# Down projection with the hidden tile stationary, final norm on token rows, and four smaller moves, in a streaming-encoder block on eight cores

## The chip, the cores and the metric

The kernel runs on all 8 cores of one Trainium2 chip. Each core computes its own 256 output frames and shares nothing with the others while it runs. The metric is the device time in microseconds of the slowest core, taken as the median of several runs. Engines: PE is TensorE's matmul side and PEld its weight loads, DVE is VectorE, ACT is ScalarE, POOL is GpSimd, SP is SyncE, which issues the DMAs.

## The reference, cut to what matters

```python
D_MODEL = 1024; SEQ = 2048; N_META = 16; N_HEADS = 8; HEAD_DIM = 64; D_FF = 2688

def rmsnorm(x, g):
    return x * lax.rsqrt(jnp.mean(x * x, axis=-1, keepdims=True) + EPS) * g

h = jnp.concatenate([meta, x], axis=1)                      # (1, 2064, 1024)
z = rmsnorm(h, norm1_g) @ w_in                              # q, k, v, forget logits, pool channels
a = forgetting_attention(q, k, v, f_logit)                  # causal softmax with a decay per key
p = multiscale_pool(u, w_pool, pool_scale)
h = h + jnp.concatenate([a, p], axis=-1) @ w_out
up = causal_dwconv(rmsnorm(h, norm2_g) @ w_up, conv_w, conv_b)
gate, val = up[..., :D_FF], up[..., D_FF:]
h = h + (jax.nn.silu(gate) * val) @ w_down
y = rmsnorm(h, normf_g)[:, N_META:]
```

## The kernel before, in words

Activations lie with channels on the 128 partitions and frames along the free axis: 1024 channels are `KT` = 8 tiles. A core owns `SETS` = 2 sets of `SET` = 128 frames (`OWN` = 256), and with a halo of two frames a set is `SN` = 130 and both are `QN` = 260 columns. A product that wants more than the short float of one pass is done in three passes (`PASSES`): each operand is split into a rounded part "hi" (written by ACT) and the rest "lo" (by DVE), and hi·hi, hi·lo and lo·hi are summed in a PSUM bank.

Every engine runs its own program in the order in which the source writes it (blocks `sync`, `gpsimd`, `scalar`, `vector`, `tensor`), and semaphores hold them together. The stages in order of time:

- Queries and pool channels of the own frames, then values of all 2064 frames in eight blocks of 256 (`values(b)`, matmuls L1426). Behind block `b` PE runs `stats(b + 2)` (L1408): it sums the squares of a later block over all channels. ACT squares the eight channel tiles into `x_sq`, DVE adds 4 tiles to 4 and 2 to 2 (`add_squares`, L978), and PE multiplies the two tiles left with a matrix of ones, in full float.
- Keys in five chunks of 416 columns or less (`keys`, `last_keys`, L1380).
- Attention, head by head: `for h in range(HEADS): for n in range(NS)` with `NS` = 17 key tiles. In a slot (h, n) PE computes the scores of the tile (L1536, L1537, and L1477 for the causal mask), weighs the values with a probability of three slots ago (`weigh`, L1546), and runs one or two of the next head's `maxima` (L1493), a rough score whose running maximum DVE keeps (`run_first`, `run_second`; L1033, L1036, L1041). `MAX_HALVES` says in which half slot of head h the 17 maxima of head h+1 stand: `1 + x * 20 // NS`. In slot `TURN_AT` = 12 PE transposes the maximum (L1503), in slot `SPREAD_AT` = 14 it spreads it (L1510). The keys of the next head have to be rounded for this by ACT: `key_hi` (L736) writes five chunks of `K2`, the first of them behind the exponential of slot 16, the others between the first exponentials (L745) of the next head.
- In the last head the sums' reciprocals (DVE, L1063), `spread_sums` (PE, L1520) and `normalise` (DVE, L1068) of the first three pairs of heads are done in slots `INV_AT` = 1, 2, 4; the pool map and the split of the mixed tile `cat` fill other slots (`cat_split`, `cat_lows`, `map_out`; the order is `CAT_ORDER`).
- Output projection (`mix`) and residual, second norm, with squares added one by one.
- Feed-forward with 21 tiles of 128 hidden channels: for each, a gate and a value matmul group (`up_tile`, 24 matmuls of 260 columns each, L1380), scaling, a three-tap convolution, silu and product on DVE and ACT, and two tiles later `down_tile(j)` (L1664). There the weight tile (128 hidden channels by 128 outputs) is loaded into the array and the hidden tile `hid` of 256 frames streams past it: 8 output tiles times 3 passes, 24 matmuls of 256 columns, summed in five banks, `y_ps = bank[3:8]`, over all 21 tiles. DVE splits three weight tiles in a step (L952), SP reloads them.
- Tail. DVE adds the bank sums to `h2` (L1350), ACT squares (L939), POOL adds tile to tile (L636), PE sums over channels with `token_squares` (L1687), ACT takes the root (L942), DVE inverts and makes a diagonal (L1358, L1360), PE spreads it over the partitions (L1701), ACT and DVE multiply by the gain of each channel (L935, L1356), and DVE by the factor (L1372). SP then stores four pieces (L525).

```python
for half in (4, 2): nc.vector.tensor_tensor(xq[:, 0:half, 0:n], xq[:, 0:half, 0:n], xq[:, half:2 * half, 0:n], ALU.add)
for n in range(NS):
    exps(h, n)
    if h + 2 < HEADS and n == NS - 1: key_hi(h + 2, 0)
```

## Time and profile before

| | |
|---|---|
| median of 3 runs | 567.0 us (566.96 to 582.27) |
| the profiled execution | 566.67 us |
| its span, slowest core (7) | 564.9 us |
| spans of the 8 cores | 562.9 to 564.9 us |
| mean granted TensorE clock | 0.991 to 0.993 on all cores |
| PE busy | 541.3 us, 96% of the span |
| DVE, ACT, POOL busy | 403.9, 310.6, 82.9 us |
| DMA | 71.17 MB, mean 126 GB/s |

The span goes from the first to the last instruction of a core; the execution's own time is 1.8 us longer. Busy time of PE is modelled at its ends, so where PE never waits the distance from start to start of its matmuls is what counts. A name in a row is that of the tensor written, an arrow, and the tensors read; numbers of buffers are left out there.

### The profile page before, as it was taken

The page shows a single profiled execution, that of the slowest core. Times are in us where ns is not written, and L with a number is a line of the kernel's source. Part 1 is how long each engine was busy: PE and PEld are TensorE (multiplying, and loading weights), DVE is VectorE, ACT ScalarE, POOL GpSimd, SP SyncE. Part 2 cuts the span into 40 slices and gives each one's busy share as a digit, 9 for nine tenths or more (in the row PEclk, how much of TensorE's full clock was granted, in tenths as well). Part 3 has the DMA queues.
Part 4 walks back from the last instruction along what each step waited for, and adds up shares of the span by engine and source line. Part 5 has one row for each costly group of instructions (what it writes and reads, how often), then busy time and mean ns, then how long its engine had stood idle before and what let it go on. Part 6 is the DMA issues. An engine that isn't in the chain of part 4 may idle for free.

```text
span 564.9 us, 10691 instructions; the slowest of 8 cores (562.9 to 564.9 us)
## 1 busy us (share of the span) xinstructions
PE 541.3 (96%) x4092; PEld 527.7 (93%) x4092; DVE 403.9 (71%) x750; ACT 310.6 (55%) x604; POOL 82.9 (15%) x65
## 2 busy tenths in 40 slices
PE   1999999999999999999999999999999999999994
PEld 1999999999999999988888889999999999999993
DVE  4797566776376545466666665879999999889845
ACT  6665567773766232077878767673445444443533
POOL 1000000001695001054445230000000000000001
PEclk9999999999999999999999999999999999999996
DMA  8943234241253420311321162746677676555302
GB/s 228 333 173 80 87 98 143 82 136 25 83 151 93 119 74 4 91 39 39 93 59 39 39 185 84 202 129 199 193 210 208 205 201 203 187 171 181 99 2 74
DMA packets 29490, 71.17 MB, mean 126 GB/s; under 512 B 2560, under 2 KB 17024, under 8 KB 28800
## 3 DMA queue, kind: packets, MB, share of 16 engines
q1 hardware_dynamic: 29440, 70.49, 43.0%
q8 instruction: 33, 0.54, 0.4%
q14 instruction: 17, 0.14, 0.1%
HBM read 65.20 MB, written 1.05 MB: 117 GB/s over the span
## 4 chain that ended last, share of the span: by engine, by line
PE 93%; DVE 2%; DMA 1%; ACT 1%; issue 1%; POOL 0%; POOLq 0%; SPq 0%; DVEq 0%
PE bank L1380 45%; PE bank L1426 17%; PE bank L1664 10%; PE bank L1546 8%; PE bank L1493 3%; PE bank L1537 3%; PE bank L1536 2%; DMA raw<-in_w_q 1%; PE bank L1408 1%; PE bank L1510 1%; PE bank L1477 1%; ACT K L736 1%; PE bank L1503 0%; DVE first_lo L952 0%; DVE sums L1063 0%
## 5 line engine op out<-in xcount | busy, mean ns | idle before, releaser
L745 ACT ACTIVATE prob<-bank,gate 128x260 f32<-128x260 f32 (+3 forms) x136 | 56.3, 424 | 40.3 <-PE bank L1537 19.0
L1426 PE MATMUL bank<-WV_hi,xT_hi 128*128 128x260 f32 x272 | 78.2, 288 | 0.0
L1426 PE MATMUL bank<-WV_hi,xT_lo 128*128 128x260 f32 x272 | 77.0, 283 | 0.0
L1426 PE MATMUL bank<-WV_lo,xT_hi 128*128 128x260 f32 x272 | 76.7, 282 | 0.0
L1546 PE MATMUL bank<-prob,V 128*65 128x260 f32 (+3 forms) x272 | 68.3, 334 | 0.0
L1380 PE MATMUL bank<-xk_hi,WK_hi 128*128 128x416 f32 (+1 forms) x160 | 56.6, 354 | 0.0
L1380 PE MATMUL bank<-xk_lo,WK_hi 128*128 128x416 f32 (+1 forms) x160 | 55.6, 347 | 0.0
L1380 PE MATMUL bank<-xk_hi,WK_lo 128*128 128x416 f32 (+1 forms) x160 | 55.5, 347 | 0.0
L1426 PEld LDWEIGHTS bank<-WV_hi,xT_hi 128*128 128x128 f32 x272 | 51.2, 188 | 0.2
L1426 PEld LDWEIGHTS bank<-WV_lo,xT_hi 128*128 128x128 f32 x272 | 51.1, 188 | 0.2
L1426 PEld LDWEIGHTS bank<-WV_hi,xT_lo 128*128 128x128 f32 x272 | 51.2, 188 | 0.0
L1493 PE MATMUL bank<-Q,K 128*128 128x260 f32 (+3 forms) x136 | 45.0, 334 | 1.7 <-ACT K L736 1.7
L1536 PE MATMUL bank<-Q,K 128*128 128x260 f32 (+3 forms) x136 | 46.0, 338 | 0.0
L700 ACT ACTIVATE xk_hi<-raw,small 128x416 fp32r<-128x416 f32 (+1 forms) x40 | 24.9, 639 | 34.0 <-PE bank L1380 23.4
L1285 DVE SCALAR_TENSOR_TENSOR cv<-up,small,cv 128x256 f32<-128x256 f32 x84 | 40.6, 485 | 2.9
L968 DVE SCALAR_TENSOR_TENSOR xk_lo<-raw,small,xk_hi 128x416 fp32r<-128x416 f32 (+1 forms) x40 | 27.6, 718 | 17.7 <-ACT xk_hi L700 17.5
L1380 PE MATMUL bank<-xg_hi,slot_a_hi 128*128 128x260 f32 x136 | 38.8, 285 | 0.0
L1380 PE MATMUL bank<-xg_lo,slot_a_hi 128*128 128x260 f32 x136 | 38.5, 283 | 0.0
L1380 PE MATMUL bank<-xg_hi,slot_a_lo 128*128 128x260 f32 x136 | 38.3, 282 | 0.0
L1537 PE MATMUL bank<-Q,K 128*128 128x260 f32 (+3 forms) x136 | 37.9, 279 | 0.0
L573 POOL TENSOR_TENSOR K<-K 64x2064 fp32r<-64x2064 f32 x7 | 32.3, 4617 | 31.9 <-ACT K L736 31.8
L924 ACT ACTIVATE hid_hi<-cv 128x256 fp32r<-128x256 f32 x21 | 8.8, 419 | 50.0 <-DVE cv L1296 50.0
(249 smaller groups left out, 1710.1 us busy)
## 6 DMA issues: line engine op xcount, KB each, us to landing
raw_late<-in_w_gate SPq DMA_DIRECT2D x21, 512.0 KB, 3.3
raw_late<-in_w_value SPq DMA_DIRECT2D x21, 512.0 KB, 4.4
raw_late<-in_w_down SPq DMA_DIRECT2D x21, 512.0 KB, 3.8
x_raw<-in_xb SPq DMA_DIRECT2D x14, 512.0 KB, 5.1
raw<-in_xk SPq DMA_DIRECT2D x32, 208.0 KB, 2.9
K<-K SPq DMA_DIRECT2D x8, 516.0 KB, 4.2
raw_late<-in_w_out SPq DMA_DIRECT2D x5, 512.0 KB, 8.0
raw_first<-in_w_u SPq DMA_DIRECT2D x4, 512.0 KB, 15.8
```

The source lines that it names most:

```text
L573: nc.gpsimd.tensor_tensor(K1[h % 2][rows, :], K32[rows, h // 2, :], K2[h % 2][rows, :].bitcast(F32), ALU.subtract).then_inc(klo_done, 1)
L700: nc.scalar.activation(to.hi[:, 0:n], key_raw(x), ACT.Copy, scale=const("g1", k)).then_inc(xkhi_done, 1)
L745: nc.scalar.activation(prob[s % PROBS][:, c0:QN], score_ps[s % 3][:, c0:QN], ACT.Exp, scale=SCALE, bias=gate[:, n, h:h + 1]).then_inc(exp_ ...
L968: nc.vector.scalar_tensor_tensor(to.lo[:, 0:n], key_raw(x), const("g1", k), to.hi[:, 0:n].bitcast(F32), ALU.mult, ALU.subtract).then_inc(x ...
L1285: nc.vector.scalar_tensor_tensor(sets(to[:, :]), sets(up[w][:, :])[:, :, tap:SET + tap], t[tap], sets(to[:, :]), ALU.mult, ALU.add).then_i ...
L1380: mm = nc.tensor.matmul(dst, w.part(a)[:, w0 + k * P:w0 + (k + 1) * P], moving(b, k), start=first and x == 0 and y == 0, stop=last and x = ...
L1426: mm = nc.tensor.matmul(v_ps[v % 4][:, 0:VH], x.part(a)[:, k, cols], WV.part(c)[:, w0:w0 + VH], start=k == 0 and y == 0, stop=k == KT - 1 ...
L1493: mm = nc.tensor.matmul(ps[:, c0:QN], K2[h % 2][:, k0:k0 + P], Q2[:, h, c0:QN], start=True, stop=True)
L1536: nc.tensor.matmul(ps[:, c0:QN], K2[h % 2][:, k0:k0 + P], Q2[:, h, c0:QN], start=True, stop=False)
L1537: mm = nc.tensor.matmul(ps[:, c0:QN], K1[h % 2][:, k0:k0 + P], Q1[:, h, c0:QN], start=False, stop=True)
L1546: nc.tensor.matmul(o_ps[h % 2][0:VD, c0:QN], V32[:, n, h, :], prob[s % PROBS][:, c0:QN], start=n == 0, stop=True, skip_group_check=True).t ...
L1664: mm = nc.tensor.matmul(part, w.part(a)[:, m * P:(m + 1) * P], hid[j % 2].part(b)[:, :], start=j == 0 and y == 0 and (m % 2 == 0 or m == K ...
```

## The change

1. `down_tile` has its operands turned: the hidden tile of one set (128 hidden channels by 128 frames) is loaded into the array, and 512 columns of `w_down` stream past it. The result has frames on the partitions. Per tile there are 2 sets times 2 halves times 3 passes, 12 matmuls of 512 columns, into four full banks (`y_ps = bank[3:7]`, listed in `Y_BANKS`).
2. `residual()` stands ahead of down tile 0 on PE: 16 matmuls in full float turn `h2` (128 by 128 each) with the identity into the same four banks, so that the sum starts from the residual.
3. The final norm works on frames as rows. ACT squares each bank with a running sum (`square`), DVE adds the two halves' sums, ACT takes the root, DVE the reciprocal. Two banks are multiplied by the gain on DVE and by the factor on ACT (`gains`, `scaled`), two in one DVE instruction (`normed_rows`). The POOL adds, `token_squares`, the diagonal and its matmul are gone.
4. The gain comes as rows, `gf_rows` (128 x 1024, 512 KB), in a new DMA behind that of `x_own`. The output is stored as four pieces of 128 x 512.
5. `add_squares` adds once more (one tile to one) for the parts from 2 on, and `stats` has one matmul there in place of two.
6. ACT's `key_hi(h + 2, 0)` stands ahead of the exponential of slot 16, not behind it, and all maxima stand half a slot later.
7. In the last head the third of the first three normalisations moves from slot 4 to 7, the reciprocals of the second group from slot 0 to 2, `spread_sums(2)` waits for the copy of head 6, and the `cat` split follows in another order.

```diff
-MAX_HALVES = [[x for x in range(NS) if 1 + x * 20 // NS == half] for half in range(2 * NS)]
+MAX_HALVES = [[x for x in range(NS) if 2 + x * 20 // NS == half] for half in range(2 * NS)]
-INV_AT = [1, 2, 4]
+INV_AT = [1, 2, 7]
-CAT_ORDER = [0, 1, 2, 4, 5, 6, 7, 3]
+CAT_ORDER = [0, 1, 4, 2, 5, 6, 7, 3]
+HALF = D // 2
+Y_BANKS = [(t, c) for t in range(SETS) for c in range(2)]
+Y_ORDER = [1, 0, 2, 3]
+def adds(part):
+    return 2 if part < 2 else 3
...
             sp.dma_start(x_own[:, :, :], i_["x_own"]).then_inc(own_landed, 16)
+            sp.dma_start(gf_rows[:, :], i_["gf_rows"]).then_inc(gf_landed, 16)
...
+            for b in Y_ORDER:
+                t, c = Y_BANKS[b]
+                sp.wait_ge(y_normed[b], 1)
+                sp.dma_start(out[:, t, c * HALF:(c + 1) * HALF], y_out[b]).then_inc(y_stored[b], 16)
...
+                    if h + 2 < HEADS and n == NS - 1:
+                        key_hi(h + 2, 0)
                     exps(h, n)
...
-                    if h + 2 < HEADS and n == NS - 1:
-                        key_hi(h + 2, 0)
...
+            def square(b):
+                act.wait_ge(y_done, b + 1)
+                if b:
+                    act.wait_ge(squared_done, b)
+                nc.scalar.activation(squared, y_ps[b][:, :], ACT.Square, accum_out=y_sums[:, b:b + 1])
+            def root(t):
+                act.wait_ge(summed, t + 1)
+                nc.scalar.activation(root_tok[:, t:t + 1], y_sums[:, 2 * t:2 * t + 1], ACT.Sqrt, scale=1.0 / D, bias=eps[:, :])
+            def scaled(b):
+                t, c = Y_BANKS[b]
+                act.wait_ge(y_gained, b)
+                act.wait_ge(rstdf, t + 1)
+                nc.scalar.activation(y_out[b], y_out[b], ACT.Copy, scale=root_tok[:, t:t + 1])
...
-                for step, half in enumerate((4, 2)):
+                for step, half in enumerate((4, 2, 1)[0:adds(part)]):
...
-                    if (h, n) == (HEADS - 1, 0):
+                    if (h, n) == (HEADS - 1, 2):
                         reciprocals(1, 0, RECIPS)
...
+            def gains(b):
+                t, c = Y_BANKS[b]
+                dve.wait_ge(squared_done, b + 1)
+                nc.vector.tensor_tensor(y_out[b], y_ps[b][:, :], gf_rows[:, c * HALF:(c + 1) * HALF], ALU.mult)
+            def normed_rows(b):
+                t, c = Y_BANKS[b]
+                dve.wait_ge(rstdf, t + 1)
+                nc.vector.scalar_tensor_tensor(y_out[b], y_ps[b][:, :], root_tok[:, t:t + 1],
+                                               gf_rows[:, c * HALF:(c + 1) * HALF], ALU.mult, ALU.mult)
...
-                for k in range(2):
-                    mm = nc.tensor.matmul(stat_ps[:, 0:n], ones[:, :], xq[:, k, 0:n], start=k == 0, stop=k == 1)
+                left = KT >> adds(part)
+                for k in range(left):
+                    mm = nc.tensor.matmul(stat_ps[:, 0:n], ones[:, :], xq[:, k, 0:n], start=k == 0, stop=k == left - 1)
...
+                if p == PAIRS - 2:
+                    pe.wait_ge(o_copied, 2 * (HEADS - 1))
...
-                for m in range(KT):
-                    part = y_sums(m, m + 1)
+                for n, (t, c) in enumerate(Y_BANKS):
                     for y, (a, b) in enumerate(PASSES):
-                        mm = nc.tensor.matmul(part, w.part(a)[:, m * P:(m + 1) * P], hid[j % 2].part(b)[:, :],
+                        mm = nc.tensor.matmul(y_ps[n][:, :], hid[j % 2].part(a)[:, t * SET:(t + 1) * SET],
+                                              w.part(b)[:, c * HALF:(c + 1) * HALF], start=False,
...
+            def residual():
+                for n, (t, c) in enumerate(Y_BANKS):
+                    for x in range(HALF // P):
+                        nc.tensor.matmul(y_ps[n][:, x * P:(x + 1) * P],
+                                         h2[:, c * (HALF // P) + x, t * SN + HALO:(t + 1) * SN], ident[:, :],
+                                         start=x == 0, stop=False, skip_group_check=True)
```

PE at the start of head 1, where the maxima of head 2 begin; the numbers are those of buffers, `Q2,K20` marks a maximum, `Q2,K21` and `Q1,K11` the scores of head 1, `prob` the weighing. Before:

```order
L1546 MATMUL bank3<-prob1,V32 65x130
L1536 MATMUL bank1<-Q2,K21 128x260
L1537 MATMUL bank1<-Q1,K11 128x260
L1546 MATMUL bank3<-prob2,V32 65x130
L1493 MATMUL bank5<-Q2,K20 128x260
L1536 MATMUL bank2<-Q2,K21 128x260
```

Now:

```order
L1568 MATMUL bank3<-prob1,V32 65x130
L1558 MATMUL bank1<-Q2,K21 128x260
L1559 MATMUL bank1<-Q1,K11 128x260
L1568 MATMUL bank3<-prob2,V32 65x130
L1558 MATMUL bank2<-Q2,K21 128x260
L1559 MATMUL bank2<-Q1,K11 128x260
L1512 MATMUL bank5<-Q2,K20 128x260
```

The first maximum now stands behind the scores of the next slot, two matmuls later.

ACT at the same place, the end of head 0; `prob4` is the exponential of its slot 16, `prob5` the first of head 1, and `K20<-K32` a chunk of the rounded keys of head 2. Before:

```order
L745 ACTIVATE prob3<-bank2,gate 128x130
L745 ACTIVATE prob4<-bank0,gate 128x128
L736 ACTIVATE K20<-K32 64x416
L745 ACTIVATE prob5<-bank1,gate 128x260
L736 ACTIVATE K20<-K32 64x416
```

Now:

```order
L746 ACTIVATE prob3<-bank2,gate 128x130
L737 ACTIVATE K20<-K32 64x416
L746 ACTIVATE prob4<-bank0,gate 128x128
L746 ACTIVATE prob5<-bank1,gate 128x260
L737 ACTIVATE K20<-K32 64x416
```

The first chunk of the keys has changed places with the last exponential of the head.

PE where the down projection begins, now: the last matmul of the third value tile, the residual, and down tile 0 (`slot_b` is the weight tile that streams, `hid0` the one that is loaded).

```order
L1398 MATMUL bank1<-xg_hi,slot_d2_lo 128x260
L1696 MATMUL bank3<-ident,h2 128x128 x4
L1696 MATMUL bank4<-ident,h2 128x128 x4
L1696 MATMUL bank5<-ident,h2 128x128 x4
L1696 MATMUL bank6<-ident,h2 128x128 x4
L1684 MATMUL bank3<-slot_b_hi,hid0_hi 128x512
L1684 MATMUL bank3<-slot_b_lo,hid0_hi 128x512
```

Sixteen matmuls are new here, and the down tile behind them is 12 matmuls of 512 columns where it was 24 of 256.

## Rows read from the trace of the kernel before

**Rows 1.** The page: busy time, chain by engine, group of exponentials (busy, mean ns)

```profile
PE 541.3 (96%) x4092; PEld 527.7 (93%) x4092; DVE 403.9 (71%) x750; ACT 310.6 (55%) x604; POOL 82.9 (15%) x65
...
PE 93%; DVE 2%; DMA 1%; ACT 1%; issue 1%; POOL 0%; POOLq 0%; SPq 0%; DVEq 0%
...
L745 ACT ACTIVATE prob<-bank,gate 128x260 f32<-128x260 f32 (+3 forms) x136 | 56.3, 424 | 40.3 <-PE bank L1537 19.0
```

**Rows 2.** Windows: us; PE, PEld, DVE, ACT, POOL busy (x); PEclk, DMA share, GB/s

```profile
59.29:146.00 86.71, 86.71 (x703) 85.99 (x702) 58.57 (x97) 55.63 (x133) 1.84 (x1) 1.00 0.34 96
165.00:215.00 50.00, 50.00 (x270) 49.92 (x269) 28.27 (x53) 22.34 (x42) 12.80 (x16) 1.00 0.33 89
398.00:544.30 146.30, 146.30 (x1224) 146.30 (x1223) 130.81 (x226) 63.96 (x88) 0.00 (x0) 1.00 0.59 177
552.99:564.90 11.91, 4.05 (x23) 3.10 (x22) 5.38 (x13) 3.10 (x8) 1.66 (x3) 0.62 0.31 88
```

**Rows 3.** The chain, values stage: start us, us, what

```profile
59.29 0.86 PE bank L1408 x4
```

**Rows 4.** Waits of PE: us in total, times, longest us

```profile
PE bank L1493 <- ACT K L736: 1.7, 6, 0.3
```

**Rows 5.** Timeline of PE at the start of head 1: start us, us, what

```profile
252.04 0.38 PE L1546 MATMUL bank<-prob,V 128*65 128x130 f32 x2
252.63 0.39 PE L1493 MATMUL bank<-Q,K 128*128 128x260 f32 x1 [0.20 <-ACT K L736]
252.85 0.28 PE L1536 MATMUL bank<-Q,K 128*128 128x260 f32 x1
...
253.21 0.38 PE L1546 MATMUL bank<-prob,V 128*65 128x130 f32 x2
...
253.55 0.28 PE L1536 MATMUL bank<-Q,K 128*128 128x260 f32 x1
```

**Rows 6.** Timeline ahead of the transposes of slot 12

```profile
260.76 0.23 PE L1536 MATMUL bank<-Q,K 128*128 128x130 f32 x1
...
260.93 0.60 PE L1546 MATMUL bank<-prob,V 128*65 128x260 f32 x2
...
261.49 0.43 DVE L1041 TENSOR_TENSOR run_first<-run_first 128x260 f32<-128x260 f32 x1
...
262.15 0.41 PE L1503 MATMUL bank<-ident,run_first 128*128 128x128 f32 x2
```

**Rows 7.** Timeline of PE in the last head

```profile
334.64 0.28 PE L1537 MATMUL bank<-Q,K 128*128 128x260 f32 x1
335.93 0.46 PE L1520 MATMUL bank<-sums,halves 128*128 128x260 f32 x1 [1.00 <-DVE cat L1068]
```

**Rows 8.** The chain: one spread of a maximum, and one feed-forward step

```profile
249.98 0.69 PE bank L1510 x6
...
535.91 2.88 PE bank L1664 x24
538.78 5.76 PE bank L1380 x48
```

**Rows 9.** The chain in the tail

```profile
554.71 1.66 PE bank L1687 x12
...
556.39 0.27 ACT root_tok L942
```

**Rows 10.** Operations of the tail by line: duration ns min/median/max, first and last start

```profile
L939 ACT ACTIVATE cat<-h x5: 400/630/634, 551.6 to 553.9; 128x512 f32<-128x512 f32 x3, 128x256 f32<-128x256 f32 x2
L935 ACT ACTIVATE h<-h,small x4: 493/496/497, 554.2 to 556.9; 128x256 f32<-128x256 f32 x4
L1372 DVE TENSOR_TENSOR h<-h,bank x4: 680/682/689, 558.6 to 560.4; 128x512 f32<-128x512 f32 x4
L525 SPq DMA_DIRECT2D out<-h x4: 392/396/543, 559.3 to 561.1; - x4
DMA to landing us min/median/max: 3.3/3.4/3.7
```

More of the change, by code:

```diff
@@ L201, in tile_sets, with adds_through @@
     return ap.rearrange("p k (s c) -> p k s c", s=SETS)
+def adds(part):
+    return 2 if part < 2 else 3
+def adds_through(part):
+    return sum(adds(x) for x in range(part + 1))
 class Pair:
@@ L294, in encoder_block @@
         run = [run_first, run_second]
-        sqf = cat32[:, :, 0:OWN]
-        (x_raw, x_sq), (Q1, Q2), (x_own, hid) = region(
+        squared = h2[:, :, :].rearrange("p k c -> p (k c)")[:, 0:HALF]
+        y_flat = cat32[:, :, :].rearrange("p k c -> p (k c)")
+        y_out = [y_flat[:, b * HALF:(b + 1) * HALF] for b in range(len(Y_BANKS))]
+        (x_raw, x_sq), (Q1, Q2), (x_own, hid, gf_rows) = region(
             2 * KT * (META + 2 * P) * 4,
@@ L300, in encoder_block @@
             lambda at: (sb("Q1", [P, HEADS, QN], F32R, at), sb("Q2", [P, HEADS, QN], F32R, at)),
-            lambda at: (sb("x_own", [P, KT, QN], F32, at), [pair(f"hid{s}", [P, OWN], at) for s in range(2)]))
+            lambda at: (sb("x_own", [P, KT, QN], F32, at), [pair(f"hid{s}", [P, OWN], at) for s in range(2)],
+                        sb("gf_rows", [P, D], F32, at)))
         top = fe[:, 0, 0:4]
@@ L633, in _ @@
                     after(OUT_EARLY[h])
-            for m in range(KT // 2 - 1):
-                pool.wait_ge(sqf_done, m + 1)
-                nc.gpsimd.tensor_tensor(sqf[:, 2 * m, :], sqf[:, 2 * m, :], sqf[:, 2 * m + 1, :], ALU.add) \
-                    .then_inc(sqf_added, 1)
         @block.scalar
@@ new lines, in add_sums, with token_factor @@
+            def add_sums(t):
+                dve.wait_ge(squared_done, 2 * t + 2)
+                nc.vector.tensor_tensor(y_sums[:, 2 * t:2 * t + 1], y_sums[:, 2 * t:2 * t + 1],
+                                        y_sums[:, 2 * t + 1:2 * t + 2], ALU.add).then_inc(summed, 1)
+            def token_factor(t):
+                dve.wait_ge(rootf, t + 1)
+                nc.vector.reciprocal(root_tok[:, t:t + 1], root_tok[:, t:t + 1]).then_inc(rstdf, 1)
+            def normed_rows(b):
+                t, c = Y_BANKS[b]
+                dve.wait_ge(rstdf, t + 1)
+                nc.vector.scalar_tensor_tensor(y_out[b], y_ps[b][:, :], root_tok[:, t:t + 1],
+                                               gf_rows[:, c * HALF:(c + 1) * HALF], ALU.mult, ALU.mult) \
+                    .then_inc(y_normed[b], 1)
@@ L1374, in _ @@
+            dve.wait_ge(gf_landed, 16)
+            add_sums(0)
+            gains(1)
+            gains(2)
+            token_factor(0)
+            add_sums(1)
+            normed_rows(0)
+            token_factor(1)
+            normed_rows(3)
         @block.tensor
@@ L1678, in _ @@
             for kind, j in MLP[2:]:
+                if (kind, j) == ("down", 0):
+                    residual()
                 if kind == "down":
@@ L1682, in _ @@
                     up_tile(j, ("gate", "value").index(kind))
-            def token_squares(m, first=False, last=False):
-                for e in range(2):
-                    mm = nc.tensor.matmul(root_ps[:, e:e + 1], sqf[:, m, e * P:(e + 1) * P], ones[:, 0:1],
-                                          start=first and e == 0, stop=last, skip_group_check=True)
-                return mm
-            pe.wait_ge(rstd2, 1)
-            for m in range(0, KT - 2, 2):
-                pe.wait_ge(sqf_added, m // 2 + 1)
-                token_squares(m, first=m == 0)
-            for m in (KT - 2, KT - 1):
-                pe.wait_ge(sqf_done, m - 2)
-                mm = token_squares(m, last=m == KT - 1)
-            mm.then_inc(statf_done, 1)
-            pe.wait_ge(diagf_done, 1)
-            nc.tensor.matmul(factor_ps[:, 0:OWN], ones[:, :], token_diag[:, :], start=True, stop=True) \
-                .then_inc(spreadf_done, 1)
 def host(inputs):
```

112 lines of the change are left out of this document (38 added, 74 removed).

## The prediction, made before the changed kernel ran

> **What bounds the kernel now.** I read the page first: PE is busy 96% of the span and makes 93% of the chain that ended last [rows 1], so the reader is to see that only three things count: PE time taken away or added, a wait of PE, and what lies behind PE's last matmul. Then a table by stage [rows 2]. In the values, the keys and the feed-forward PE never idles, at a granted clock of 1.00 (the upper level, 2.4 GHz). DVE has room in each of them: 68% in the values, 89% in the feed-forward (130.81 of 146.30), where one step of PE is 2.88 + 5.76 = 8.64 us [rows 8]; over sixteen steps the chain gives 8.62. So a PE step could lose 0.9 us before DVE set the pace. Third, PE's waits and the timelines at their places [rows 4 to 7]. Fourth, the tail: the last down matmul starts at 552.71 and lasts 0.28, so from 552.99 to 564.90 there are 11.91 us in which PE does 4.05 us of small things at a mean clock of 0.62 [rows 2]. That is the largest piece without product work after the start.
>
> **The stats.** The two full-float matmuls of 256 columns take 0.86 us [rows 3]; seven such rows stand in the chain, 59.29 to 133.55, for the parts 2 to 8. One goes from each: 7 x 0.43 = 3.0 us. What pays is one more DVE operation of 256 columns, 0.43 us by one of 260 (L1041, [rows 6]): 3 us in 87 where DVE is 68% busy. PE's product work hides it, some 96 matmuls of 0.12 us between two sums; without that cover each sum would cost PE the 0.43 that it saves. I take -3.0; the bounds are -3.0 and -2.6.
>
> **Head starts.** Six times PE waits for the first key chunk [rows 4]. The profile puts 0.2 to 0.3 us of idle on it, but the distance says more: from the weighing at 252.04 over the maximum to the scores at 252.85 are 0.81 us, and the same three one slot later, without a wait, 253.21 to 253.55, are 0.34 [rows 5]. The wait costs 0.47 us, six times 2.8 us. In the changed order the first maximum stands behind two more matmuls (0.24 us) and the weighing no longer has it behind itself, while ACT writes the chunk one exponential (0.42 us on the mean, [rows 1]) earlier: together over 0.6 us, more than the 0.47. The exponential that is now later has three slots until it is weighed. What is late next is the transposing in slot 12. The last maximum's final DVE operation ends at 261.92 and the transposes begin at 262.15 [rows 6]. The last maximum moves behind the scores of slot 10 (260.76 to 260.93, 0.17 us), so DVE ends at 262.09, and the loading of the transposes' operand wants it about 0.1 earlier than 262.15. I take 0.07 us of new wait in seven heads, 0.5 us. Sum -2.3; bounds -2.8 and 0.
>
> **Last head.** PE stands from 334.64 + 0.12 to 335.93, 1.17 us, behind 1.8 us of reciprocals on DVE, which are now queued behind the second normalisation [rows 7]. In their place the second spread waits for the first normalisation, by the DVE times at most 0.2 us. By slot 7 the reciprocals and the copy of head 6 (slot 5, ACT) have been done for over a slot, and behind the waiting spread stand a weighing and, a slot on, the pool map, which have three slots' room. -0.95, bounds -1.2 and -0.5.
>
> **Down tiles.** A tile takes 2.81 to 2.88 us in 20 rows of the chain, mean 2.85, one of which stands in [rows 8]. 260 columns take 5.76 / 48 = 120.0 ns, 416 columns 50.00 / 269 = 185.9 ns [rows 2]: 0.422 ns a column and about 12 ns fixed. So 512 columns should take 185.9 + 96 x 0.422 = 226.5 ns, a tile 12 x 0.2265 = 2.72, and 0.12 us are saved 21 times, rounded down to 2.4 us since a bit of the 2.85 belongs to the change from one group to the other. The streamed columns are the same 6144; only twelve fixed costs go. No row has 512 columns: at 2.4 GHz with no fixed cost a tile would be 2.56 (-6.1 us in all), and if the fixed cost grew with the length to 24 ns there would be no gain (0). I take the line through the two rows, since 416 is near.
>
> The row says a fixed 12 ns for each matmul that starts full speed. The Trainium skill, "TensorE: Matmul & The Clock Gate", section "Wait — 56ns, not 53.3ns?", says start to start is N / 2.4 GHz plus about 2.5 ns, 215.7 ns for 512 columns; at 260 columns that would be 110.8 ns and the trace has 120.0, so here it is not borne out. By the rule's 215.7 a tile would be 2.59 and the whole sum 3.1 us lower, by its 2.5 ns on both sides the tiles would gain only 0.6 us.
>
> **Residual.** Sixteen full-float matmuls of 128 columns, each of which the trace counts as two: 32 pieces on PE's path. The nearest row is the spread, four such pieces and two of 4 columns in 0.69 us, 0.115 each [rows 8]. Below it lies the streaming alone, a quarter of the stats row's 0.43 (0.107), above it pieces of one column, 1.66 / 12 = 0.138 [rows 9]. 32 x 0.115 = +3.7, bounds +3.4 and +4.4. Nothing hides it, since PE does not idle here.
>
> **The weight rows.** `gf_rows` is 512 KB on SP's queue behind `x_own` and ahead of the last weight tile of the output projection, which SP issues only when DVE has freed its raw slot, so the new transfer fills a gap. I take 0. If it held that tile up, the piece would be late by at most its own landing, 3.3 to 3.7 us for half the size [rows 10], less the time for which a tile waits for its turn; bound +0.5.
>
> **Tail.** Let T be the end of the last matmul. Bank b is ready at T - 0.68 x (3 - b). ACT needs 0.63 for a square of 512 columns [rows 10], so the third ends at T + 0.0; the running sum stands in no row, between nothing and one short operation of 0.27 [rows 9]. First root to 0.27, fourth square to 0.9. DVE: second product from 0.1 to 0.85 (0.68 each, [rows 10]), reciprocal, sum of the second set to 1.2, first fused product to 1.95, reciprocal to 2.15, last product to 2.9. ACT's root is at 1.5, its scalings (0.63, and 0.1 for a scale from memory, as 0.496 against 0.400 at 256 columns [rows 10]) end at 2.2 and 2.9. The first store goes out at 2.2, the last at about 3.4, since each issue takes 0.4. Before, it was 5.56 us from the first issue to the end and 3.7 from the last [rows 10]: T + 7.1 by the last, T + 7.8 by the first. The stores leave in rows of 2 KB rather than 512 B, so I take T + 7.0 against 11.91: -4.9. Bounds: T + 6 (stores faster) and T + 8.5 (the running sum dear, stores bound by bandwidth), -5.9 and -3.4.
>
> **The sum.** -3.0 - 2.3 - 0.95 - 2.4 + 3.7 - 4.9 = -9.85. The profiled execution took 566.67, 1.8 more than its span, and lies 0.3 below the median of the runs shown: 566.67 - 9.85 = 556.8, and 557.0 with a part of that 0.3. Of the title's large edit, the turned projection with its residual costs PE 1.3 us net; it pays through the tail. All bounds at their good end give 551.6, all at their bad end 565.
>
> **Rivals.**
> - The fixed cost of a matmul fades with its length. For it: only two lengths are read, and a long stream hides a weight load better. Against: 12 ns at 260 as at 416. A tile would be 2.56 to 2.6, the time 553.5.
> - The wait moves to the transposes. For it: 0.2 us of room for 0.17 us of delay, in seven heads. Against: the room just holds. If each head loses 0.4 us the gain is gone: 559.5.
> - The tail gives less: the squares with a running sum take one operation longer each, and the stores are bound by bandwidth. For it: the pieces stored are as large as before, with 3.6 us of transfer. Against: the longer rows. T + 9 gives 559.0.
> - Slower: streams of 512 columns from the weight slots run below one column a cycle, at each of the 252 matmuls. For it: none so long stands in the trace, and DVE writes into the same slots meanwhile. Against: 416 columns keep the rate with DVE beside them [rows 2]. From 266 ns a matmul on (9.85 / 252 = 39 ns more) the change loses; at a quarter more, 283 ns, it is 571.
> - The change does not do what it says: the waits at the head starts stay since the chunk is bound by ACT's exponential. Against: the chunk waits for scores that are done when ACT comes to it. It would be 559.5 too, and counts with the second.
>
> **How the numbers follow.** As summed 0.60, of it 0.12 below the 2% line; fading cost 0.12; waits moved or kept 0.14; tail 0.09; slower 0.05, of it 0.03 beyond 2%. A measurement of this kernel tells about 2% from no change, that is 555.7 and 578.3. So faster 0.24, within 0.73, slower 0.03. The range must reach both 553.5 and the moved waits: 553.6 to 561.5; the likeliest case alone has 555.0 to 559.3.
>
> **What would show it.** One stats matmul of 0.43 us in seven places of the chain; no wait of PE for K at head starts, and transposes that start within 0.1 us of where they did in the slot; a down tile of 2.7 us in 12 matmuls about 226 ns apart; 16 residual matmuls with 3.7 us in the chain; 7.0 us from the last down matmul's end to the span's end, the first store 2.2 us behind it. Wrong would be a step above 8.6 us, PE idle in the values or the feed-forward, or a tail over 9 us.

## The result and the profile after

The changed kernel takes 0.9874 of the time of the kernel before, with a 95% interval of 0.9845 to 0.9902: 567.0 us become 559.9, and by the interval 558.2 to 561.4. Predicted were 557.0, with a range of 553.6 to 561.5, no gain beyond 2%. So the direction and the range hold, and 2.9 of the 10 us forecast did not come. In some profiled runs of this study one or two pairs of cores show a clock of 0.94 and a longer span in whatever kernel runs; all rows here are of cores at 0.99 or more, and of the changed kernel cores 0, 1, 4 and 5 are compared with the same four of the kernel before.

The cores of the changed kernel first: span and mean granted clock.

```profile
core 0: 556.6 us, clock 0.995
core 1: 555.3 us, clock 0.996
...
core 4: 557.4 us, clock 0.996
core 5: 556.0 us, clock 0.996
```

The mean of these four spans is 556.33 us, before it was 563.55 (564.1, 562.9, 564.3, 562.9): 7.22 less. Over the full-clock cores of every execution on record it is 8.0 less (564.29 us over 172 cores, 556.25 over 32), since the start and the tail vary from core to core. I cut both chains of PE at the same instructions and took the mean over the four cores. Within a row the four agree to 0.15 us, but for the start and the tail.

| Stretch | before | after | difference | predicted |
|---|---|---|---|---|
| span's start to first value matmul | 40.41 | 40.88 | +0.47 | 0 |
| first value to first key matmul (stats) | 103.93 | 100.90 | -3.03 | -3.0 |
| first key matmul to spread of head 1 | 104.08 | 103.98 | -0.10 | 0 |
| spread of head 1 to spread of head 7 | 81.41 | 79.45 | -1.96 | -2.3 |
| last spread to the closing eight weighings | 15.43 | 14.63 | -0.80 | -0.95 |
| from there to the end of the start of the feed-forward | 42.55 | 42.56 | +0.01 | 0 |
| feed-forward with the residual, to the last matmul's end T | 163.64 | 166.46 | +2.82 | +1.3 |
| T to the span's end | 12.10 | 7.46 | -4.64 | -4.9 |

Now the rows behind the table, of the changed kernel's core 4. In the chain of the values stage a stats stop is one matmul (two pieces) instead of two [rows 3]:

```profile
119.14 0.43 PE bank L1427 x2
119.58 11.54 PE bank L1445 x96
```

The table by stretch (columns as in [rows 2]) has PE busy without a gap in the values and the feed-forward, at a clock of 1.00, and the stretch behind T at 7.33 us where 11.91 stood:

```profile
59.29:143.00 83.71, 83.71 (x689) 83.35 (x688) 61.11 (x103) 55.30 (x132) 1.84 (x1) 1.00 0.35 99
...
398.00:542.90 144.90, 144.90 (x1017) 135.83 (x1016) 127.55 (x221) 62.97 (x87) 0.00 (x0) 1.00 0.54 171
550.07:557.40 7.33, 0.00 (x0) 0.00 (x0) 2.62 (x7) 2.48 (x8) 0.00 (x0) 0.72 0.46 143
```

The start of head 1, to be laid beside [rows 5]. The first maximum now stands between the scores at 249.41 and the weighing at 249.65, 0.12 us on either side, and its row has no idle time in brackets. The maximum behind the weighing is the second one, and from that weighing to the scores are 0.34 us, where 0.81 stood with the wait.

```profile
249.41 0.28 PE L1559 MATMUL bank<-Q,K 128*128 128x260 f32 x1
249.53 0.28 PE L1512 MATMUL bank<-Q,K 128*128 128x260 f32 x1
249.65 0.38 PE L1568 MATMUL bank<-prob,V 128*65 128x130 f32 x2
249.78 0.37 PE L1512 MATMUL bank<-Q,K 128*128 128x260 f32 x1
249.99 0.28 PE L1558 MATMUL bank<-Q,K 128*128 128x260 f32 x1
```

Head 1 is one of two kinds. At the start of head 2 the kernel before (core 7) took 0.96 us for the same three, not 0.81:

```profile
265.51 0.38 PE L1546 MATMUL bank<-prob,V 128*65 128x130 f32 x2
266.24 0.39 PE L1493 MATMUL bank<-Q,K 128*128 128x260 f32 x1 [0.35 <-ACT K L736]
266.47 0.28 PE L1536 MATMUL bank<-Q,K 128*128 128x260 f32 x1
```

In the changed kernel the first maximum of that head does not wait, but the load of the fourth one (PEld), the first that needs the second key chunk, does:

```profile
263.84 0.19 PEld L1512 LDWEIGHTS bank<-Q,K 128*128 128x128 f32 x1 [0.25 <-ACT K L737]
```

Ahead of the transposes ([rows 6]) DVE ends its last operation at 258.72 and the transposes start at 258.79, right behind the score matmul at 258.68; nothing waits.

```profile
258.29 0.43 DVE L1054 TENSOR_TENSOR run_first<-run_first 128x260 f32<-128x260 f32 x1
...
258.68 0.27 PE L1559 MATMUL bank<-Q,K 128*128 128x130 f32 x1
258.79 0.53 PE L1522 MATMUL bank<-ident,run_first 128*128 128x128 f32 x3
```

In the last head the wait of [rows 7] is down from 1.17 us to 0.31 (329.70 + 0.12 to 330.13); it is the normalisation on DVE, to 329.98, that the second spread waits for:

```profile
329.56 0.42 DVE L1081 TENSOR_TENSOR cat<-o_sb,bank 128x260 f32<-128x260 f32 x1 [0.81 <-PE bank L1542]
329.70 0.28 PE L1559 MATMUL bank<-Q,K 128*128 128x260 f32 x1
...
330.13 0.68 PE L1542 MATMUL bank<-sums,halves 128*128 128x260 f32 x2
```

The chain at the start of the down projection, for [rows 8]: residual, a down tile, a pair of up groups.

```profile
383.61 3.57 PE bank L1696 x32
387.18 2.81 PE bank L1684 x12
389.99 5.78 PE bank L1398 x48
```

And the end, for [rows 9, 10]: PE's last two matmuls, then ACT, DVE and SP's queue.

```profile
549.44 0.39 PE L1684 MATMUL bank<-slot_b_lo,hid_hi 128*128 128x512 f32 x1
549.67 0.40 PE L1684 MATMUL bank<-slot_b_hi,hid_lo 128*128 128x512 f32 x1
```

```profile
549.56 0.60 ACT L936 ACTIVATE h<-bank 128x512 f32<-128x512 f32 x1
...
550.06 0.19 ACT L936 ACTIVATION_READ_ACCUMULATOR h<-bank 128x1 f32 x1
550.15 0.28 ACT L941 ACTIVATE root_tok<-y_sums,eps 128x1 f32<-128x1 f32 x1
550.34 0.60 ACT L936 ACTIVATE h<-bank 128x512 f32<-128x512 f32 x1
...
551.46 1.32 ACT L948 ACTIVATE cat<-cat,root_tok 128x512 f32<-128x512 f32 x2
...
551.99 0.75 DVE L1378 SCALAR_TENSOR_TENSOR cat<-bank,root_tok,gf_rows 128x512 f32<-128x512 f32 x1
552.20 1.82 SPq L530 DMA_DIRECT2D out<-cat  x4
```

T is 550.07. The first store is issued at T + 2.13 (2.2 was forecast), the last bank is ready at 552.74 to 552.78, T + 2.7, but the four issues, 1.82 us together, stand one behind another until T + 3.95. A square takes 0.60 us, and behind each stands an instruction that reads the running sum, so that squares follow one another every 0.78 us.

### The profile page after: what moved, and what is told of

It is laid out like the page before. It is cut to its first block, busy times and chain, and to the rows that moved or that the text cites. A ratio compares the mean times of both kernels' runs of the same rounds, so it can differ in the third digit from the quotient of the medians.

```text
span 572.6 us, 10183 instructions; the slowest of 8 cores (555.3 to 572.6 us)
## 1 busy us (share of the span) xinstructions
PE 553.4 (97%) x3836; PEld 530.1 (93%) x3836; DVE 404.6 (71%) x750; ACT 310.0 (54%) x606; POOL 80.3 (14%) x62
## 4 chain that ended last, share of the span: by engine, by line
PE 96%; DMA 1%; ACT 1%; DVE 1%; issue 0%; SPq 0%; DVEq 0%; ACTq 0%
PE bank L1398 47%; PE bank L1445 19%; PE bank L1684 10%; PE bank L1568 8%; PE bank L1559 3%; PE bank L1512 3%; PE bank L1558 3%; DMA raw<-in_w_q 1%; PE bank L1427 1%; PE bank L1529 1%; PE bank L1496 1%; PE bank L1696 1%; PE bank L1522 1%; PE bank L1542 0%; ACT h L936 0%; ACT cat L948 0%
## 5 line engine op out<-in xcount | busy, mean ns | idle before, releaser
L1445 PE MATMUL bank<-WV_hi,xT_hi 128*128 128x260 f32 x272 | 83.9, 308 | 0.0
L1445 PE MATMUL bank<-WV_lo,xT_hi 128*128 128x260 f32 x272 | 82.3, 303 | 0.0
L1445 PE MATMUL bank<-WV_hi,xT_lo 128*128 128x260 f32 x272 | 82.3, 303 | 0.0
L1445 PEld LDWEIGHTS bank<-WV_hi,xT_hi 128*128 128x128 f32 x272 | 59.1, 217 | 0.3
L1445 PEld LDWEIGHTS bank<-WV_lo,xT_hi 128*128 128x128 f32 x272 | 59.1, 217 | 0.3
L1445 PEld LDWEIGHTS bank<-WV_hi,xT_lo 128*128 128x128 f32 x272 | 59.1, 217 | 0.0
L1398 PE MATMUL bank<-xk_hi,WK_hi 128*128 128x416 f32 (+1 forms) x160 | 57.9, 362 | 0.0
L1398 PE MATMUL bank<-xk_lo,WK_hi 128*128 128x416 f32 (+1 forms) x160 | 56.9, 355 | 0.0
L1398 PE MATMUL bank<-xk_hi,WK_lo 128*128 128x416 f32 (+1 forms) x160 | 56.8, 355 | 0.0
L716 ACT ACTIVATE V<-bank,rstd_tok 128x256 f32<-128x256 f32 x34 | 16.0, 470 | 44.9 <-PE bank L1445 44.9
```

The costliest lines, as they stand in the source:

```text
L1398: mm = nc.tensor.matmul(dst, w.part(a)[:, w0 + k * P:w0 + (k + 1) * P], moving(b, k), start=first and x == 0 and y == 0, stop=last and x = ...
L1445: mm = nc.tensor.matmul(v_ps[v % 4][:, 0:VH], x.part(a)[:, k, cols], WV.part(c)[:, w0:w0 + VH], start=k == 0 and y == 0, stop=k == KT - 1 ...
```

## The experiments

Stretches are read from core 4, where nothing else is said.

**Does a 512-column matmul cost more for its length or for its operands?** In the tail's rows above the matmuls are 233 ns apart, not 226.5. Run `widths` cuts three of the four banks otherwise:

```diff
+                widths = ((512,), (256, 256), (384, 128), (128, 128, 128, 128))
...
-                        mm = nc.tensor.matmul(y_ps[n][:, :], hid[j % 2].part(a)[:, t * SET:(t + 1) * SET],
-                                              w.part(b)[:, c * HALF:(c + 1) * HALF], start=False,
+                        c0 = 0
+                        for wide in widths[n]:
+                            mm = nc.tensor.matmul(y_ps[n][:, c0:c0 + wide], hid[j % 2].part(a)[:, t * SET:(t + 1) * SET],
+                                                  w.part(b)[:, c * HALF + c0:c * HALF + c0 + wide], start=False,
...
+                            c0 += wide
```

> The changed kernel with only the pieces of the down matmuls cut otherwise: bank 0 by 512 columns, bank 1 by 256 and 256, bank 2 by 384 and 128, bank 3 by four of 128, operands and roles as in the changed kernel. Read from start to start within one tile, on an undisturbed core. Length theory (what a matmul costs beyond its columns at 2.4 GHz grows with its length, whatever its operands): 256 columns take 117 to 120 ns as in the kernel before, 512 take 233, 384 about 173. Role theory (the hidden tile as the stationary operand and the weight slot as the moving one are what costs the 20 ns): 256 columns take 125 to 130 ns, since the same 20 ns or half of them stick to each instruction. The step of the feed-forward: bank 1 costs the same 0.70 us as bank 0 by the first, 0.76 or more by the second. A piece of 128 columns: 60 ns if only columns count, 110 to 120 if the weight load behind it sets a floor, and then the tile is some 0.65 us longer.

The timeline of one tile, core 0 (clock 0.996; x2 and x4 are the pieces of one pass):

```profile
543.89 0.39 PE L1687 MATMUL bank<-slot_a_hi,hid_hi 128*128 128x512 f32 x1
...
544.58 0.40 PE L1687 MATMUL bank<-slot_a_hi,hid_hi 128*128 128x256 f32 x2
...
545.28 0.40 PE L1687 MATMUL bank<-slot_a_hi,hid_hi 128*128 128x384 f32 x2
...
546.09 0.61 PE L1687 MATMUL bank<-slot_a_hi,hid_hi 128*128 128x128 f32 x4
546.54 0.61 PE L1687 MATMUL bank<-slot_a_lo,hid_hi 128*128 128x128 f32 x4
```

The three passes of a bank take 0.69 us by 512 columns (543.89 to 544.58), 0.70 by twice 256, 0.81 by 384 and 128, and the four pieces of 128 are 0.45 for a pass, 112 ns each. So 256 columns cost 117 ns in the new roles, against 118 in the old (the median over the kernel before's down tiles), and 512 cost twice that (230 ns in this tile, 2.81 / 12 = 234 in the chain's tiles): the length theory holds and the role theory falls. What a matmul takes beyond its columns at 2.4 GHz is 10 ns at 256 and 20 at 512, so it grows with the length, and halving the number of matmuls saves next to nothing. A tile of this run is 0.80 us longer than in the changed kernel, about 0.65 of it from the pieces of 128. The Trainium skill, "TensorE: Matmul & The Clock Gate", section "Wait — 56ns, not 53.3ns?", puts 512 columns at 215.7 ns from start to start; the trace has 233 and decides. The 112 ns of a short piece are no matter of columns (53 ns at 2.4 GHz). The same page of the Trainium skill, section "LDWEIGHTS (loading the stationary operand)", says that a load of 128 columns takes 128 / 1.2 = 106.7 ns, and the trace comes near with 112; that it is the load that holds the short piece was not tried by itself. A 384 could not be read alone, as the short piece behind it shifts the next start.

**Or does a matmul wait for the bank that the one before it still writes?** Run `pass_outer`:

```diff
-                for n, (t, c) in enumerate(Y_BANKS):
-                    for y, (a, b) in enumerate(PASSES):
+                for y, (a, b) in enumerate(PASSES):
+                    for n, (t, c) in enumerate(Y_BANKS):
```

> The changed kernel with the three passes outermost and the four banks innermost in the down tile, so that no matmul adds to the bank that the one before it has just written. Theory (it is the length alone): 512 columns still 233 ns from start to start, the tile 2.80 us. Rival (a matmul waits some ns because it adds to words of the bank that the one before it still writes): 512 columns fall to 216 to 220 ns, the tile to 2.6 us. In the tail the four banks are done within 0.7 us instead of 2.1, so the squares run one behind another after the end of the last matmul: four times 0.78 less what overlaps, and the end comes 1.5 to 2.5 us later than in the changed kernel, measured from the last matmul.

The chain and the timeline's last matmuls, core 1:

```profile
385.59 2.81 PE bank L1684 x12
```

```profile
547.38 1.10 PE L1684 MATMUL bank<-slot_b_hi,hid_lo 128*128 128x512 f32 x4
```

Still 2.81 us, and four matmuls 233 ns apart (1.10 less the 0.40 of one, over three distances): the bank is not it. From T to the end are 8.4 to 8.8 us over six cores instead of 7.1 to 7.8, 1.2 us more, a little under the 1.5 expected: what the staggered banks are worth.

**What is the residual worth, and does it hide anything?** Run `no_residual` leaves the addition of h2 out:

```diff
-                if (kind, j) == ("down", 0):
-                    residual()
...
-                                              w.part(b)[:, c * HALF:(c + 1) * HALF], start=False,
+                                              w.part(b)[:, c * HALF:(c + 1) * HALF], start=j == 0 and y == 0,
```

> The changed kernel without the residual's matmuls: the addition of h2 to the feed-forward's result is left out, and the first pass of down tile 0 starts its banks. Theory (PE is the bound there and nothing else is late): the stretch from the last mixing instruction to the end of down tile 0 is 3.57 us shorter, the waits stay as they are, and the whole is 3.5 us shorter. Rival (down tile 0 then waits for the hidden tile or for a weight's lower half, which came ready under the residual's cover): PE shows an idle time ahead of down tile 0 and the gain is smaller by it; with a full loss of cover it is 1 to 2 us.

The chain, core 1:

```profile
379.97 3.02 PE bank L1398 x25
382.99 2.81 PE bank L1684 x12
```

No gap opens: the down tile follows the up groups at once. From the first down tile's start to T are 162.90 us (382.99 to 545.89) against 166.46 with the residual: 3.56 less, its whole price.

**Cheaper as transposes?** The same sixteen pieces in run `turned_residual`:

```diff
-                                         start=x == 0, stop=False, skip_group_check=True)
+                                         start=x == 0, stop=False, is_transpose=True, skip_group_check=True)
```

> The changed kernel with the 16 residual matmuls (128 columns in float32, two pieces each, 3.57 us) issued as PE transposes, one piece each: 16 times 0.12 us (three transposes in a head take 0.37) is 1.9 us, so the step between the mixing and down tile 0 is 1.6 to 1.7 us shorter and the kernel with it, ratio to the kernel before about 0.984. Rival: a transpose into a bank that is added to afterwards costs as much as the two pieces, or waits for the stationary load each time (0.19 us each, 3.0 us): gain 0.5 us or nothing.

```profile
382.83 1.75 PE bank L1696 x16
384.58 2.80 PE bank L1684 x12
```

(The chain of core 1.) 1.75 us instead of 3.57, since a transpose is one piece of 109 ns where the full-float product is two. The kernel is at 0.9837 of the kernel before (0.9795 to 0.9879), as expected. It rests on a matmul being able to add to what a transpose wrote. The Trainium skill, "PSUM — Partial Sum Buffer", section "The four PSUM rules", says that a full-float transpose sets the bits that make a later matmul add; no row shows such bits.

**The stats alone undone.** Run `stats_two_sets`:

```diff
-    return 2 if part < 2 else 3
+    return 2
```

> The changed kernel with the sums of squares of x added to two sets again in the seven later parts (the stats matmuls take two sets, DVE adds once less). Theory (PE is the bound of the values stage, and DVE has room): each of the seven stats stops costs 0.86 us on PE again, and the values stage, from the first value matmul to the first key matmul, goes from 100.9 back to 103.9 us. Rival (part of the gain in that stage came from other places, such as the shorter wait for the lower halves): it goes back by clearly less than 3.0 us, 1.5 to 2.5.

```profile
121.13 0.86 PE bank L1427 x4
```

From the first value matmul (41.97) to the first key matmul (145.87) are 103.90 us again, in all four cores 103.87 to 103.90. All of the 3.0 us comes from the seven matmuls; the added sum on DVE costs nothing.

**Which of the two moves takes the wait at the head starts away?** Run `key_behind_exp` undoes the rounding's place, run `maxima_early` that of the maxima:

```diff
-                    if h + 2 < HEADS and n == NS - 1:
-                        key_hi(h + 2, 0)
                     exps(h, n)
                     if 1 <= h < HEADS - 1 and n < CHUNKS - 1:
                         key_hi(h + 1, n + 1)
+                    if h + 2 < HEADS and n == NS - 1:
+                        key_hi(h + 2, 0)
```

> The changed kernel with the first rounding of the keys of head h+2 behind the last exponential again, and the maxima still half a step later. Theory A (the later maxima alone take the wait away, 0.5 us of slack for a rounding of 0.4): PE shows no wait for K at the head starts, a head still takes 13.23 us. Theory B (the moved rounding is what takes it away): the wait of 0.2 to 0.3 us is back in 6 heads, a head takes 13.4 to 13.5 us, and the whole 1.0 to 1.8 us more.

```diff
-MAX_HALVES = [[x for x in range(NS) if 2 + x * 20 // NS == half] for half in range(2 * NS)]
+MAX_HALVES = [[x for x in range(NS) if 1 + x * 20 // NS == half] for half in range(2 * NS)]
```

> The changed kernel with the maxima half a step earlier again, and the rounding of the keys still ahead of the last exponential. Theory A (the later maxima are what takes the wait away): the wait for K is back, in whole or half, a head takes 13.4 to 13.6 us, and the transposes sit in their slot without a wait. Theory B (the rounding alone is enough): no wait for K at the head starts, a head takes 13.2 to 13.25 us, and the new places of the maxima brought nothing. Both parts needed: 13.3 us or more in each of the two runs.

Idle time of PE's loads (PEld) ahead of the maxima until ACT's write of K, core 4, over all heads (us, times): the kernel before, `key_behind_exp`, `maxima_early` and the changed kernel, a fence each.

```profile
ACT K L736: 3.1, 6
```

```profile
ACT K L737: 1.5, 6
```

```profile
ACT K L737: 1.8, 9
```

```profile
ACT K L737: 0.7, 3
```

The six heads take 80.72 us without the moved rounding and 80.13 with the early maxima, against 79.40 with both and 81.40 with neither. A head is 0.22 and 0.12 us longer than the changed kernel's 13.23. `key_behind_exp` gives what its theory B wanted (13.45, 1.3 us in all, a wait of 0.17 or 0.31 in six heads), but that theory took the moved rounding for the whole cause, and `maxima_early` shows a wait of 0.20 in six heads with the rounding moved: in neither run is a head 13.2, so neither part alone would do, and the two parts add (1.32 + 0.73 = 2.05, and both bring 2.00). The 13.36 of `maxima_early` is just under the 13.4 that theory A there wanted, and over the 13.3 set for "both needed".

**The last head alone undone.** Run `last_head_back` (with the reciprocals, the splits of the concatenation and the wait of the third spread as they were before):

```diff
-INV_AT = [1, 2, 7]
+INV_AT = [1, 2, 4]
...
-CAT_ORDER = [0, 1, 4, 2, 5, 6, 7, 3]
+CAT_ORDER = [0, 1, 2, 4, 5, 6, 7, 3]
...
-                    if (h, n) == (HEADS - 1, 2):
+                    if (h, n) == (HEADS - 1, 0):
```

> The changed kernel with the last head's order as in the kernel before (third spread of the sums behind step 4 instead of 7, the reciprocals at step 0, the pairs of the concatenation in the old order). Theory: the last head, from its first score matmul to the eight closing weigh matmuls, goes from 14.63 back to 15.4 us, with PE waiting for the reciprocals ahead of spread 2 or 3. Rival (the gain there came from the later maxima and the freed ScalarE, not from this order): it stays below 14.9 us.

```profile
324.23 0.71 PE bank L1529 x6
```

```profile
326.57 1.63 DVE sums L1076
...
328.24 0.44 DVE cat L1081
328.67 0.14 issue
328.81 0.68 PE bank L1539 x2
...
339.66 0.89 PE bank L1565 x8
```

The chain leaves PE for the reciprocals again, and 324.23 to 339.66 is 15.43 us: the whole 0.8 comes from this order.

**The parts without the turned projection.** Run `old_down` is the kernel before with the edits of the last four runs and nothing of the turned projection, residual and tail.

> The other half of the change alone: the kernel before with its down projection, residual and final norm, and the sums of squares to one set, the key rounding ahead of the exponential, the later maxima and the last head's new order. Theory (the parts add up): stats 3.0, heads 2.0 and last head 0.8 us less, 561.0 to 561.5 against 567.0, ratio 0.990; so the turned down projection with its tail is worth 1.3 to 1.8 us of the change's 7. Rival (the parts help one another, as where the old tail's longer DVE chain would eat part of it): 562.5 or more, and the turned part is worth 3 us or more.

It is at 0.9907 of the kernel before (0.9889 to 0.9924), 561.7 us. That is a little over the 561.0 to 561.5 expected and under the rival's 562.5. The turned projection with its tail is worth the rest, 0.9907 - 0.9874 = 0.33%, 1.9 us; the table has +2.82 - 4.64 = -1.8. The two intervals overlap, so the whole times alone would not show it; the mean spans over full-clock cores do, each good to about 0.2 us: 564.29 us before (172 cores), 558.30 in `old_down` (40), 556.25 in the changed kernel (32), so 6.0 for the four smaller moves, whose rows give 5.8, and 2.05 for the turned projection with its tail. The parts add up.

**Is the tail bound by the issues or by the transfers?** Three runs on top of `turned_residual`. `store_queues` gives the store of bank 2 to ACT:

```diff
+                if b == 2:
+                    continue
...
+            t, c = Y_BANKS[2]
+            act.wait_ge(y_normed[2], 1)
+            act.dma_start(out[:, t, c * HALF:(c + 1) * HALF], y_out[2]).then_inc(y_stored[2], 16)
```

> The kernel of turned_residual with bank 2's store issued by ScalarE behind its own scaling, the other three by SP. In the changed kernel the four issues take 1.82 us one behind another on SP (0.45 each) and the last bank, ready at 2.7 us behind the last matmul, is issued 0.7 us later. Theory (the issues are the bound of the tail): the last issue comes 0.4 to 0.5 us earlier and the end with it, 6.8 us from the end of the last matmul instead of 7.3. Rival (the transfers are the bound: 1.05 MB at some 400 GB/s are 2.6 us from the first store on, whatever the queue): the end moves by 0.2 us or less. Against the kernel before: 0.983 by the first, 0.984 by the second.

`early_set` has that too, and finishes token set 0 sooner (DVE first, then ACT):

```diff
-            add_sums(0)
-            gains(1)
-            gains(2)
-            token_factor(0)
-            add_sums(1)
-            normed_rows(0)
+            gains(0)
+            add_sums(0)
+            token_factor(0)
+            gains(2)
+            add_sums(1)
+            normed_rows(1)
...
             square(3)
+            scaled(0)
             root(1)
-            scaled(1)
```

> The kernel of store_queues with the first token set finished earlier: bank 0 multiplied by the gains while DVE idles, set 0's factor ahead of bank 2's gains, bank 0 scaled by ScalarE between the last square and the second root, bank 1 by DVE behind the sum. First store some 0.45 us earlier (1.7 us behind the last matmul instead of 2.1), the last bank ready 0.25 us later (3.0 instead of 2.7). If the transfers are the bound, the end comes 0.3 to 0.45 us earlier than in store_queues; if the last issue is, 0.2 us later.

`early_set_one_queue` is `early_set` with all stores on SP.

> The kernel of early_set with all four stores issued by SP, in the order of the banks. In store_queues the second queue brought nothing (from the end of the last matmul to the end of the span 7.0 to 8.3 us over eight cores, against 6.9 to 7.9 with one queue), while the earlier first store of early_set brought 0.8 us (6.2 to 6.95). Theory (the transfers are the bound, counted from the first store): the tail stays at 6.2 to 7.0 us. Rival (with the first store early, the last issue becomes the bound, 0.4 us later on one queue): 6.6 to 7.4 us. Whole: 0.983 of the kernel before by the first.

From T to the span's end (the mean over the cores at full clock, with least and most, and the number of cores):

| Kernel | first store behind T | last issue starts behind it | T to the end |
|---|---|---|---|
| `turned_residual` | 2.12 | 1.4 | 7.36 (6.92 to 7.91, 8) |
| `store_queues` | 2.12 | 0.9 | 7.62 (6.97 to 8.32, 8) |
| `early_set` | 1.59 | 1.2 | 6.55 (6.24 to 6.95, 4) |
| `early_set_one_queue` | 1.59 | 1.6 | 6.96 (6.70 to 7.48, 8) |

In `store_queues` the last issue starts 0.5 us earlier and the end comes no earlier: over the eight cores the stores land 3.40 us behind their issue on the mean (2.2 to 4.8), where they took 2.99 (2.1 to 4.0). The issue theory, which wanted an end at 6.8 us, falls for that kernel. The Trainium skill, "DMA: Bandwidth & Descriptors", section "Queues, rings and completion order", says that SP's and ACT's queues are rings on the same 16 engines; the longer landings are in keeping with it.

How far such a mean can be trusted is seen from six other kernels whose tail is that of `turned_residual`: theirs go from 7.00 us (`stats_two_sets`) to 7.56 (`maxima_early`). So the 0.8 us by which `early_set` is below `turned_residual` is more than this scatter, but the 0.4 between `early_set` and `early_set_one_queue` is not. The mean span over the full-clock cores of every execution says it with more cores, each good to about 0.2 us: 554.61 us for `turned_residual` (36 cores), 554.40 for `store_queues` (44), 553.89 for `early_set` (34) and 554.13 for `early_set_one_queue` (36). The earlier first store is worth 0.5 us, as the transfers' side of `early_set` had it (0.3 to 0.45), and not the 0.2 us later of the other. The second queue is worth 0.2 us with either order, which is not clear of the noise; whether the issues count once the first store is early, the rival to the last run, stays open.

As whole kernels: `store_queues` 0.9836 (0.9817 to 0.9855), `early_set` 0.9831 (0.9807 to 0.9855), `early_set_one_queue` 557.0 and 557.2 us in its two shortest runs, for which no interval is given. The whole times don't tell these three from one another or from `turned_residual`.

## Why the prediction came out as it did

- **Stats**, -3.0 forecast, -3.03 measured, and undone alone it gives all of it back. The reason holds too: the DVE operation has cover.
- **Head starts**, -2.3 forecast, -1.96 measured. The number is near because misses cancel. The wait at the start is gone, but it was worth more than 6 x 0.47: the six places cost 0.47 and 0.62 us in turn, 3.3 us in all. The 0.5 us of new wait at the transposes did not come. What failed is the step "What is late next is the transposing in slot 12": late next was the second key chunk, for which the prediction has no term. In every second head the load of the fourth maximum waits 0.25 us for it, 0.7 us in three heads. ACT now has the exponential of slot 16 and the first of the next head between the two chunks, and in head 2 the second one starts 1.34 us behind the first (261.90 to 263.24) where it was 1.07 (265.12 to 266.19, core 4). A further 0.08 or 0.09 us a head, 0.5 us in all, is lost in the slots behind, and no single row shows where. So a head of the one kind gained 0.39 us and one of the other 0.28 (13.50 and 13.63 us became 13.11 and 13.35). That either edit alone would do was nowhere claimed; without the moved rounding a head loses 0.22 us of it, without the later maxima 0.12.
- **Last head**, -0.95 forecast, -0.80 measured. The new wait of the spread for the normalisation was called at most 0.2 us and is 0.31.
- **Down tiles**, -2.4 forecast. The feed-forward is 2.82 us longer with 3.57 of residual, so the tiles gave 0.75, 0.036 each. The term was mis-sized: the line through 260 and 416 columns, 0.422 ns a column and 12 ns fixed, does not go on to 512. It was taken from two stages of unlike products, and 416 is the cheapest length for its size in this kernel (0.447 ns a column against 0.461 at 260 and 0.455 at 512). A length of the same product settles it: 117 ns at 256 and 233 at 512. The bound named in the prediction, a cost that grows with the length to 24 ns, was nearer than the value taken, and the fading cost, the rival at 0.12, is excluded.
- **Residual**, +3.7 forecast, +3.57 measured, without cover, as `no_residual` shows.
- **Tail**, -4.9 forecast from 11.91 us, -4.64 measured over four cores (12.10 to 7.46). The first store is where the schedule had it. Two small things were off in opposite ways: the running sum's 0.19 us stands behind each square, and the root and the last square found room in it. The end varies by 0.7 us from core to core with the landings, and the mean of this same tail goes from 7.00 to 7.56 us over six further kernels of this study. The old tail has 12.20 over all eight cores. So the forecast is met within the scatter, and the 0.26 us by which it missed say nothing.
- **Weight rows**: 0 forecast, and the stretch that holds their last tile has +0.01.
- **Start**: nothing was forecast, +0.47 came. The first value matmul starts anywhere from 38.9 to 42.7 us in the cores of this study's kernels, whose programs are nearly alike up to there. Over all eight cores of the kernel before its mean is 40.78, and the kernels with the changed order have 40.55 to 40.95. So this is the choice of four cores and no effect of the change, but it stands in the compared spans.

Against the sum of -9.85: the tiles 1.65 short, the start 0.47, the heads 0.34, the tail 0.26, the last head 0.15, and the rest cancels. The likeliest case, "as summed", had 555.0 to 559.3 as its own range, and 559.9 lies just outside, for the one term.

## What to carry to other kernels

Fewer and longer matmuls saved next to nothing here (0.036 us of 2.85 a tile) once a matmul is longer than the 112 ns that even a piece of 128 columns takes: count the streamed columns, not the instructions, and take the price of a new length from the same product, not from a line through others. An identity product in full float is two pieces where a PE transpose is one. In a tail that ends in stores, look at when the first one leaves before looking at how many queues there are.

## What the runs showed of the hardware

- From start to start at a granted clock of 1.00: 117 to 118 ns for 256 columns in either role of the operands, and 233 to 234 for 512 in the new role, whether the bank changes at each matmul or not; 112 for 128 (full-float piece or short float alike), 109 for a transpose of 128.
- An activation with a running sum is two instructions on ACT, 0.60 and 0.19 us for 512 columns out of PSUM; the next one starts 0.78 us after the first, and a small root of 0.28 fits in between without delay.
- With one queue the four stores of 256 KB land 2.0 to 4.7 us behind their issue, and the mean of an execution goes from 2.67 to 3.15 us. With a second queue the mean is 3.40 (2.2 to 4.8) in `store_queues` and 2.76 (2.1 to 3.6) in `early_set`, one execution each.
